# A two-layer attention and mixture-of-experts block: for experts 9 to 16 the last natively multiplied K-tile goes to three passes, and ACT takes over half of a scaling

## The diff under test

For the experts with index 8 to 15 the first K-tile too is multiplied in three passes. `split_from` gives 0 for them, so ACT rounds all four K-tiles of the first half of gate and up (2,048 elements of a partition in place of 1,536), DVE subtracts as many, and the copy of the turned tokens' first 128 columns in plain fp32 is gone: they are rounded with the other 384, and their low part is subtracted with the others. `copied` changes with it, since these experts make no plain copy that PE would wait for. For the rows of indices 7 to 13 ACT scales the right half also, directly behind the left one, and DVE does not.

```diff
 def copied(e):
-    return e + 1 if SPLIT_FROM else min(e + 1, FIRST_SPLIT) + max(0, e - N_EXPERTS + 1)
+    return min(e + 1, LATE) + max(0, e - N_EXPERTS + 1)

 def split_from(e):
-    return SPLIT_FROM - 1 if e >= LATE else SPLIT_FROM
+    return 0 if e >= LATE else SPLIT_FROM
...
+        def on_act(e):
+            return LATE - 1 <= e < N_EXPERTS - 2
...
             def rows_down(e):
...
-                nc.scalar.activation(xn[:, e % 4, 0:512], G[2][:, :], ACT.Copy,
-                                     scale=slot_weight[:, EXPERT_AT[e]:EXPERT_AT[e] + 1]).then_inc(y_left, 1)
+                scale = slot_weight[:, EXPERT_AT[e]:EXPERT_AT[e] + 1]
+                nc.scalar.activation(xn[:, e % 4, 0:512], G[2][:, :], ACT.Copy, scale=scale).then_inc(y_left, 1)
+                if on_act(e):
+                    act.wait_ge(down_done, 2 * (e + 1))
+                    nc.scalar.activation(xn[:, e % 4, 512:1024], G[3][:, :], ACT.Copy, scale=scale).then_inc(y_right, 1)
...
             def rows_right(e):
+                if on_act(e):
+                    return
                 v.wait_ge(down_done, 2 * (e + 1))
```

## What the kernel has to compute

```python
def hier_moe(h, w_rg, b_rg, w_re, b_re, w_g, w_u, w_d):
    ...                                   # each token picks one group of four experts, and two experts in it
    gate = jnp.sum(jax.nn.one_hot(expert_id, N_EXPERTS, dtype=jnp.float32) * weights[..., None], axis=2)
    hid = jax.nn.silu(jnp.einsum('bsd,edf->bsef', h, w_g)) * jnp.einsum('bsd,edf->bsef', h, w_u)
    hid = hid * gate[..., None].astype(hid.dtype)
    return jnp.einsum('bsef,efd->bsd', hid, w_d)

def reference(x, ...):
    for l in range(DEPTH):                # DEPTH = 2, N_EXPERTS = 16, EXPERT_FF = 256, D_MODEL = 1024
        ...
        h = rms_norm(x, norm_ffn_g[l])
        x = x + hier_moe(h, w_router_group[l], ..., w_ff_gate[l], w_ff_up[l], w_ff_down[l])
    return x
```

## Baseline

| what | before |
|---|---|
| median of 3 runs (lowest to highest) | 1377.67 us (1377.3 to 1379.5) |
| the profiled execution's own time; its span | 1377.52 us; 1375.7 us |
| busy share PE, DVE, ACT, POOL | 98%, 68%, 44%, 57% |
| chain that ended last: PE, DVE, ACT, DMA | 86%, 8%, 2%, 1% |
| L1313, native product of gate and up, over the kernel | 120 records of 592 ns, two for one K-tile |
| L1731, ACT, left half of the rows, median | 672 ns, 32 times |
| L2360, DVE, right half of the rows, median | 734 ns, 32 times |
| in 1305 to 1315 us: PE, DVE, ACT busy of 10.00 us; DMA | 10.00, 9.19, 7.68 us; 352 GB/s |

### Profiler output for the unedited kernel

One profiled execution on the slowest core, in us unless ns is written; L12 is line 12 of the kernel. 1 busy time (PEld: TensorE's weight loads), 2 busy tenths in 40 slices (PEclk: granted clock), 3 DMA queues, 4 the chain that ended last, 5 costly groups with the idle time before them and its releaser, 6 DMA issues.

```text
span 1375.7 us, 19997 instructions
## 1 busy us (share of the span) xinstructions
PE 1341.9 (98%) x6992; PEld 1054.8 (77%) x6992; DVE 929.7 (68%) x2019; ACT 598.7 (44%) x1250; POOL 789.9 (57%) x599
## 2 busy tenths in 40 slices
PE   7999999999999999999789999999999999999997
PEld 5888877777777877778578887777777778777784
DVE  4598866646684357999447887666467741599992
ACT  4433333343433145777444332433434421477771
POOL 4666645444345665768656575554444457557783
PEclk9999999999999999999899999999999999999999
DMA  5436422223221579999633242222322128699994
GB/s 156 132 104 172 123 84 75 72 69 106 85 68 62 197 280 343 366 372 364 152 114 93 61 123 92 75 69 74 86 87 91 62 77 290 233 379 367 360 333 106
DMA packets 115065, 225.34 MB, mean 164 GB/s; under 512 B 18666, under 2 KB 28324, under 8 KB 114958
## 3 DMA queue, kind: packets, MB, share of 16 engines
q1 hardware_dynamic: 102526, 198.64, 42.9%
q0 software_dynamic: 9936, 16.81, 5.3%
q10 hardware_dynamic: 2496, 8.52, 1.6%
HBM read 216.52 MB, written 31.25 MB: 180 GB/s over the span
## 4 chain that ended last, share of the span: by engine, by line
PE 86%; DVE 8%; ACT 2%; POOL 1%; issue 1%; DMA 1%; POOLq 0%; SPq 0%; ACTq 0%; DVEq 0%
PE bank L996 22%; PE bank L998 21%; PE bank L997 21%; PE bank L1192 4%; PE bank L1313 3%; PE bank L1204 3%; PE bank L1225 3%; PE bank L1273 2%; PE bank L1215 1%; PE bank L1146 1%; POOL w_lo L847 1%; DVE score L1995 1%; DVE probs L2065 1%; DVE mixed L1956 1%; DVE mixed L1872 1%
## 5 line engine op out<-in xcount | busy, mean ns | idle before, releaser
L841 POOL TENSOR_SCALAR w_hi<-raw 128x1024 fp32r<-128x1024 f32 (+2 forms) x142 | 148.7, 1047 | 402.6 <-PE bank L998 400.0
L847 POOL TENSOR_TENSOR w_lo<-raw,w_hi 128x512 fp32r<-128x512 f32 (+2 forms) x288 | 361.9, 1277 | 16.4 <-ACT w_hi L1776 4.6
L997 PE MATMUL bank<-w_hi,hT_lo 128*128 128x512 f32 (+2 forms) x696 | 258.5, 371 | 0.0
L996 PE MATMUL bank<-w_lo,hT_hi 128*128 128x512 f32 (+2 forms) x576 | 215.6, 374 | 2.5 <-DVE hT_lo L1880 1.0
L998 PE MATMUL bank<-w_hi,hT_hi 128*128 128x512 f32 (+2 forms) x576 | 211.6, 367 | 0.0
L996 PE MATMUL bank<-hT_lo,w_hi 128*128 128x512 f32 x384 | 159.4, 415 | 0.0
L998 PE MATMUL bank<-hT_hi,w_hi 128*128 128x512 f32 x384 | 150.7, 392 | 0.0
L997 PE MATMUL bank<-hT_hi,w_lo 128*128 128x512 f32 x384 | 150.2, 391 | 0.0
L997 PEld LDWEIGHTS bank<-w_hi,hT_lo 128*128 128x128 f32 x696 | 131.3, 189 | 20.3
L996 PEld LDWEIGHTS bank<-w_lo,hT_hi 128*128 128x128 f32 x576 | 108.5, 188 | 23.1 <-issue 1.9
L998 PEld LDWEIGHTS bank<-w_hi,hT_hi 128*128 128x128 f32 x576 | 108.3, 188 | 17.8
(11 more groups left out here) (367 smaller groups left out, 2917.4 us busy)
## 6 DMA issues: line engine op xcount, KB each, us to landing
raw<-in_w_gate SPq DMA_DIRECT2D x48, 512.0 KB, 3.9
work<-in_w_ff_gate SPq DMA_DIRECT2D x46, 512.0 KB, 6.4
work<-in_w_ff_up SPq DMA_DIRECT2D x46, 512.0 KB, 9.0
work<-in_w_ff_down SPq DMA_DIRECT2D x23, 1024.0 KB, 9.7
raw<-in_w_in SPq DMA_DIRECT2D x40, 512.0 KB, 3.7
raw<-in_w_branch SPq DMA_DIRECT2D x24, 512.0 KB, 3.6
w_lo_raw<-in_w_ff_down SPq DMA_DIRECT2D x10, 1024.0 KB, 8.9
X<-in_w_ff_gate SPq DMA_DIRECT2D x20, 512.0 KB, 6.0
```

Source lines behind the costliest of these rows:

```text
L841: nc.gpsimd.tensor_scalar(w_hi[:, two, :, 0:w], raw[:, slot, :, 0:w], 1.0, 0.0, ALU.mult, ALU.add).then_inc(split_hi, 1)
L847: last = nc.gpsimd.tensor_tensor(w_lo[:, two, kk, 0:w], raw[:, slot, kk, 0:w], w_hi[:, two, kk, 0:w].bitcast(F32), ALU.subtract)
L996: nc.tensor.matmul(out_ap, s_hi, m_lo, start=start, stop=False)
L997: nc.tensor.matmul(out_ap, s_lo, m_hi, start=False, stop=False)
```

## Expected

PE was taken to bound the kernel among the late experts; 16 x (0.86 - 0.69) = 2.7 us less there, nearly whole, gave 1375.0 us, range 1373.9 to 1377.4 us, with DVE about even and ACT's additions fitting its idle time.

## On the chip

New time over old: 1.0013, so close to no change.

The changed kernel takes 1379.28 us (median of 20 runs, 1378.01 to 1382.02), the kernel before 1377.72 us beside it (20 runs, 1376.46 to 1379.90). The ratio is 1.0013, 95% interval 1.0007 to 1.0019: 1.6 us slower by the medians, where 2.7 us faster was forecast. Some 4.3 us are to be explained. The profiled execution took 1379.38 us, with a span of 1377.6 us.

The account below looks back on a forecast made before the run.

Parts of the forecast that it names:

- The price of the product: On PE in the late experts: three passes (0.69 us) replace one native K-tile (0.86 us), 2.7 us less over 16 experts.
- off the path, DVE loses about as much as it gains: DVE, per late expert: loses a 0.73 us scaling, gains a third more subtraction of weights and tokens, about as much together.
- show almost whole: PE's chain runs without a gap among late experts to the kernel's end, so nearly all 2.7 us shows in the time.
- fits, though barely: ACT, per late expert: about 1.0 us of added scaling and rounding, against 1.40 us idle before silu.
- the other side: Late weights with ACT full delay silu, rounding and PE: 0.3 us per expert, about 1380 us; slower by over 0.2%: 0.08.
- the whole forecast gain: End time: 2.7 us less from PE's cheaper first K-tile in 16 late experts, likeliest nearly whole, giving 1375.0 us.
- the change's second part would pay for its first: Late experts: scaling moved to ACT (about 0.67 us) frees 0.73 us on DVE, about matching its added subtraction.
- The low part of the tokens: Before PE's first tile in late experts: needed one tile earlier, but was ready over 1 us before PE came to it.

## Looking back

### Why the prediction was wrong

**The price of the product was right.** One tile of the product in two native records was put at 0.86 us and in three passes at 0.69 us, 2.7 us less in 16 experts, eight in each layer. The changed kernel's chain has the three passes at 0.23 us each. One run of the changed kernel left out the loads of the late experts' down weights and DVE's added subtraction, and let POOL subtract only behind DVE; PE's and ACT's work stayed. It took 1373.61 us against 1376.60 us of the kernel before: 3.0 us less. The periods of PE, from one of the late experts 9 to 16 to the next, went from 9.49 to 9.58 us down to 9.31 and 9.42 us. The loads were not taken out of the kernel before, so a part of the 3.0 us may be theirs.

**The step that failed: "off the path, DVE loses about as much as it gains".** It added up DVE's time and did not look at POOL, so the shorter product could not show almost whole. The scaling that DVE gave up reads PSUM; the subtraction that it took on has both inputs in SBUF, as POOL's subtraction of the down weights has, and those two take turns. In one late expert of the kernel before, POOL's pair of subtractions took 4.12 us and POOL idled 0.72 us ahead of its next add. With the change DVE's subtraction of the first half of the next weights grew from 1.75 to 2.28 us. Where POOL's pair began behind it, the pair took 4.65 us, and PE waited at the down product for POOL's low part; where POOL had begun first, DVE's took 3.39 us, and PE waited for DVE's low part. With POOL held behind DVE and the loads of the down weights left out, dropping DVE's added subtraction too moved the time from 1375.94 to 1373.61 us, 2.3 us. Putting 0.59 us of DVE work that reads PSUM in its place left it at 1373.98 us, 0.9977 of the kernel before in both. What counted was whether DVE's work shares an access with POOL. As DVE ended no later in that last run, it does not show what a later DVE would cost.

The Trainium skill states this in "SBUF — State Buffer", section "Who interferes with whom": a DVE instruction with two inputs in SBUF contends with a GpSimd instruction that reads SBUF, one with at most one such input outside the 2-port modes does not, and who issues first decides who blocks. The traces agree: 3.39 us against 2.28 us for DVE behind POOL, 4.65 against 4.12 us for POOL behind DVE, and no loss by 0.59 us from PSUM.

**That ACT's added work "fits, though barely" held; that the weights would come in time did not.** In the run of 1373.61 us ACT did all its added work and PE's periods were short. The prediction saw ACT wait 0.63 us for weights and the DMA engines full, but took it only as the way to the other side. The DMA moved 358 GB/s before and 357 GB/s after, busy throughout, so in these stages the weights came no faster. With the added subtraction left out and the loads kept, a rounding of gate and up that waited 2.12 us for its weights made the rounding of the down weights late, then POOL by 3.40 us, then PE. ACT's waits in the second layer went from 0.28, 0.47 and 0.63 us to 1.48, 1.44 and 1.33 us. With POOL held behind DVE, leaving out the down loads took the time from 1378.62 to 1375.94 us, 2.7 us; with the added subtraction gone and the loads kept it was 1377.13 us, level with before.

**The main cause**, then, is that the engines beside PE had hardly any slack to give: the subtractions of DVE and POOL, which share an access to SBUF, and, late in a layer, the transfers each took back what PE had gained. With the loads left out and POOL held behind DVE, PE's first six periods in the second layer still averaged 9.58 us, against 9.54 us in the kernel before; with the added subtraction gone too they averaged 9.37 us. Taken away in turn from the changed kernel with POOL held behind DVE (1378.62 us), the loads gave 2.7 us and then the added subtraction 2.3 us, together 5.0 us, and what was left was the whole forecast gain. They hide each other: without the loads alone the kernel took 1378.73 us, not told apart from the change. How the 4.3 us of the changed kernel itself split between the two is not fixed by these runs, as they overlap there.

**That the change's second part would pay for its first** failed with it. Three passes with the scaling left on DVE took 1378.03 us, ratio 1.0011 to the kernel before, against 1.0013 with the scaling on ACT: moving it neither helped nor hurt measurably.

**The low part of the tokens**, needed one tile earlier, was judged to be ready in time. It was; no wait of PE for it shows in the late experts.

**The other side**, late weights that cost 0.3 us in each of the 16 experts, was put at about 1380 us. The loss against the forecast was 4.3 / 16 = 0.27 us, near it, but that is in part luck: the late weights were named there, the turns of DVE and POOL were not, and the range stopped short of it at 1377.4 us.

### What to carry to other kernels

Before a faster operation is counted as a gain, read from the timelines how much idle time each of the other engines has in the same period, the DMA queues too; here POOL had 0.72 us, and the weights already came up to 0.63 us late. Add up DVE and POOL together where both work on pairs of operands in SBUF, and do not set an operation from PSUM against one from SBUF as if they were the same load. When taking away one suspected wait changes nothing, take away two: here holding POOL behind DVE, leaving out the loads or leaving out the added subtraction each left 1377 to 1379 us alone, and all three together gave the 3 us.

### What the runs showed of the hardware that was not expected

The duration of a DVE record contains the time for which it is held up by POOL. With POOL held behind DVE and the loads and the added subtraction left out, the subtraction of 1,024 elements took 2.32 us when it began 1.67 us after the start of the one before it. With work from PSUM put between them it began 2.61 us after that start and took 1.38 us, and it ended 3.99 us after that start in both. That of 2,048 elements in the changed kernel's late experts took 2.28 to 2.31 us or 3.38 to 3.39 us, and nothing between.

POOL's gather is held up as well. In the run of 1373.61 us it took 1.04 us when it began just ahead of DVE's long subtraction and 3.09 us when it began just behind it; in the second case it ended 0.92 us after the end of DVE's record. POOL's timeline and DVE's:

```profile
1300.42 1.04 POOL L920 DMA_INDIRECT probs<-normed_dram,slot_token  x1 [0.31 <-issue]
...
1309.86 3.09 POOL L920 DMA_INDIRECT probs<-normed_dram,slot_token  x1 [0.30 <-issue]
```
```profile
1300.44 2.30 DVE L2363 TENSOR_TENSOR X_low<-X,hT_hi 128x2048 fp32r<-128x2048 f32 x1
...
1309.75 2.28 DVE L2363 TENSOR_TENSOR work_low<-work,oT_lo 128x2048 fp32r<-128x2048 f32 x1
```

The Trainium skill says in "SBUF — State Buffer", section "Who interferes with whom", as an inference, that descriptor generation needs the write side of the port pair that DVE and GpSimd share, and that `tensor_tensor` takes only its read side. Here the gather behind a `tensor_tensor` took 2 us longer. Whether it waited to read its row indices or to write its descriptors was not tried.
